# A decoder step in one kernel: query tiles of attention taken in pairs, a short and a long one together, instead of one after the other

## The chip, the core and the metric

The kernel runs on one core of a Trainium2 chip. The metric is the device time of one execution in microseconds (us). Engines are TensorE (matrix products; PE in the rows, its weight loads PEld), VectorE (DVE), ScalarE (ACT), GpSimd (POOL) and SyncE (SP, which issues most DMAs). Each engine executes its own list of instructions in the order of the program; semaphores tie the lists together.

## The reference

One inference step of a two-layer decoder, for a prompt of 1024 tokens and 8 samples of 4 tokens, width 1024, all in float32. The first layer joins a sparse attention (8 query heads, 2 key/value heads, head size 64) with a gMLP; the second is a gated linear recurrence. What matters here is the prompt's attention, with three branches that are summed under sigmoid gates:

```python
p_c = softmax(q . kc + bias)       # compressed: one key per block of 64 tokens
p_s = softmax(q . ks + bias)       # selected: 16 blocks of 64, all that are visible here
p_w = softmax(q . kw + bias)       # window: the last 512 keys and the query's own
o = g0 * (p_c @ vc) + g1 * (p_s @ vs) + g2 * (p_w @ vw)
y_nsa = o * silu(z)                # then one output projection with the gMLP's half
```

With 1024 tokens there are 16 blocks, so the selected branch sees every earlier key: query tile i (128 queries) has i + 1 blocks of 128 keys in it, and at most 5 in the window branch.

## The kernel before, in words

The stages are: norm and input projections (0 to 374 us of the span), the prompt's attention (375 to 663), the output projection with the second norm, the recurrent layer and its output projection. The samples' attention lies beside the input projections. Operands of products are split into a high and a low part (`*_hi`, `*_lo`, `*_hl`), so that a product of rounded operands keeps float32's precision.

The attention is a list of steps made by `attention_steps` (line 132), which TensorE, VectorE and ScalarE all walk through (ScalarE in the order of `act_order`, line 232). Its words:

- A *unit* is the scores of one query tile, branch and head: `("s", i, h)`, `("w", i, h)`, or `("c", i, 0)` for all heads of the compressed branch. TensorE computes it into one of two slots of PSUM (n % 2), so unit n waits until VectorE has read unit n - 2. VectorE adds the bias table and takes the row's minimum in one instruction (line 2386; the scores are negated), ScalarE takes the exponential with the row's sum (line 1298). The work grows with the keys: 128 (i + 1) for "s", up to 640 for "w".
- A *group* is the four heads that share a key/value head g: `(kind, i, g)`; there are 32. Its probabilities lie in one buffer for "s" and one for "w" (`probs`).
- A *block* is 128 keys of a group. TensorE turns the four heads' 128 x 128 probabilities (`turn`), ScalarE casts the high part out of PSUM (line 1306), VectorE subtracts it for the low part (line 2411), and TensorE multiplies both with the values (`values`), two blocks later in the list. All groups sum into one PSUM bank, so `copy_o` (ScalarE, line 1314) must empty it before the next group's first product.
- `back` turns a group's sum, VectorE multiplies it with gate / sum (line 2422), and GpSimd adds the branches into `acc` (`add_branches`, lines 1081 to 1099). `out` turns `acc` for the output projection.
- `c_turn` and `c_values` do the same for the compressed branch.

The tiles come in the order 0 to 7, in each the groups s0, w0, s1, w1. While a group's blocks are taken, the scores of the next group are issued, and after its last block, under `FEW`, those of the group after it too:

```python
for j, (kind, i, g) in enumerate(GROUPS):
    ...
        more = list(range(unit, last_unit(j + 1) + 1))
    ...
            take = -(-len(more) // max(1, nk - 1 - b))
```

GpSimd prepares the queries of tile i + 2 (`repeat_q`: two casts and a subtraction for each half, lines 1063 to 1067) between the two halves of tile i. SyncE loads the bias table in two halves of 512 columns just ahead of the attention (`load_bias`, line 835), and the output projection's weights after the scores that leave their place free. `FIRST_TILE` places the casts of the output projection's first tiles beside the last blocks.

## Time and profile before

| | us |
|---|---|
| Median of 3 runs (lowest to highest) | 1099.43 (1098.21 to 1100.27) |
| The profiled execution | 1097.4 |
| its span, first to last instruction | 1095.6 |
| from the first cast of a block to the end of attention | 381 to 661 |
| TensorE busy in the span | 1027.7 |
| VectorE busy in the span | 602.5 |
| ScalarE busy in the span | 451.2 |
| GpSimd busy in the span | 213.0 |

A busy TensorE is not TensorE at its peak: the ends of its instructions are modelled, and neighbours overlap. The granted clock is given as a share of 2.4 GHz; 0.50 is 1.2 GHz. "idle <-X" in a row means that the wait ahead of an instruction ended with X. A row of the windows has, for each engine, its busy us and in brackets its instructions, then the granted clock, the DMA's busy share and GB/s.

### The profile page before, as it was taken

Reading aid. Unit: us, or ns where it says so; the run is one execution under the profiler, and the core shown is the slowest. Engines: PE = TensorE matmul, PEld = TensorE weight load, DVE = VectorE, ACT = ScalarE, POOL = GpSimd, SP = SyncE. Lnnn points to the kernel's source line nnn. Section 1 sums busy time; section 2 is a strip of 40 time slices with the busy share of each in tenths; the row PEclk is TensorE's granted clock in tenths of the full one; section 3 lists DMA queues with packets and bytes.
Section 4 is the critical chain, followed back from the end, with each engine's and each line's share of the span. In section 5 each row is a group of like instructions: output and inputs, shape, how many; then the busy total and the mean of one; then the engine's idle time right before and its main releaser. Section 6 shows DMA issues by size and latency. Waiting matters only on the chain.

```text
span 1095.6 us, 15274 instructions
## 1 busy us (share of the span) xinstructions
PE 1027.7 (94%) x5833; PEld 893.6 (82%) x5833; DVE 602.5 (55%) x1164; ACT 451.2 (41%) x762; POOL 213.0 (19%) x297
## 2 busy tenths in 40 slices
PE   6999999999999877999998888999999999999997
PEld 5889879998999865778777776887988999997884
DVE  5544222232344356888888876444788655574213
ACT  5340110120212354777776671332286655553101
POOL 2210569000000423531231122001021111100000
PEclk9999999999999968999999999999999999999998
DMA  8661024114111400000000221322311111031222
GB/s 273 174 210 53 20 74 96 53 39 133 41 39 40 154 0 1 2 1 1 1 1 1 77 77 59 116 96 82 108 32 39 57 41 39 20 155 63 98 80 82
DMA packets 64567, 74.79 MB, mean 68 GB/s; under 512 B 13666, under 2 KB 48530, under 8 KB 64495
## 3 DMA queue, kind: packets, MB, share of 16 engines
q1 hardware_dynamic: 61902, 70.75, 20.7%
q0 software_dynamic: 2496, 3.04, 0.9%
q8 instruction: 47, 0.77, 0.3%
q14 instruction: 26, 0.21, 0.1%
q10 hardware_dynamic: 96, 0.03, 0.0%
HBM read 62.17 MB, written 16.34 MB: 72 GB/s over the span
## 4 chain that ended last, share of the span: by engine, by line
PE 74%; DVE 12%; ACT 5%; issue 5%; DMA 1%; POOL 1%; SPq 1%; DVEq 0%; ACTq 0%; POOLq 0%
PE ps L1464 68%; PE ps L1468 6%; DVE region_w L2386 3%; ACT p_hl L1306 2%; ACT region_w L1298 2%; DVE p_hl L2411 2%; DVE region_w L2512 1%; DVE region_w L2514 1%; DMA region_w<-in_w_in_a 1%; DVE w_outc_lo L2570 1%; ACT parts L1314 0%; DVE gated_w L2422 0%; DVE region_w L2531 0%; DMA region_w<-in_x_prompt 0%; DVE region_w L2525 0%
## 5 line engine op out<-in xcount | busy, mean ns | idle before, releaser
L1464 PE MATMUL ps<-hT_hi,w_fm_hl 128*128 128x352 f32 x768 | 153.7, 329 | 1.5 <-DVE region_w L2136 1.5
L1464 PE MATMUL ps<-h1T_hi,w_c_hl 128*128 128x352 f32 x768 | 149.9, 328 | 2.6 <-DVE h1T_lo L2442 1.5
L1464 PEld LDWEIGHTS ps<-h1T_hi,w_c_hl 128*128 128x128 f32 x768 | 129.0, 190 | 4.8 <-ACT region_w L1424 1.7
L1464 PEld LDWEIGHTS ps<-hT_hi,w_fm_hl 128*128 128x128 f32 x768 | 127.4, 190 | 3.7 <-issue 3.3
L1468 PE MATMUL ps<-ident,region_w 128*128 128x128 f32 (+1 forms) x696 | 107.9, 280 | 12.5 <-ACT region_w L1298 6.9
L1468 PEld LDWEIGHTS ps<-ident,region_w 128*128 128x128 f32 (+1 forms) x696 | 86.7, 145 | 37.9 <-DVE p_hl L2411 6.8
L2411 DVE TENSOR_TENSOR p_hl<-ps,p_hl 128x512 fp32r<-128x512 f32 x132 | 90.9, 689 | 46.3 <-ACT p_hl L1306 43.5
L1464 PE MATMUL ps<-p_hl,v_hl 128*128 128x512 f32 x264 | 95.8, 444 | 12.2 <-DVE p_hl L2411 8.8
L1306 ACT CAST p_hl<-ps 128x512 fp32r<-128x512 f32 x132 | 77.5, 587 | 70.9 <-PE ps L1468 69.9
L1298 ACT ACTIVATE region_w<-region_w,negm 128x640 f32<-128x640 f32 (+7 forms) x128 | 94.1, 738 | 5.2 <-DVE negm L2386 4.1
L2386 DVE CUSTOM_DVE_ANT_0 region_w<-ps,region_w 128x640 f32<-128x640 f32 (+7 forms) x128 | 88.4, 699 | 5.3 <-PE ps L1464 4.9
L1464 PE MATMUL ps<-h1T_lo,w_c_hl 128*128 128x352 f32 x384 | 83.4, 325 | 0.0
L1464 PE MATMUL ps<-hT_lo,w_fm_hl 128*128 128x352 f32 x384 | 81.8, 324 | 0.0
L1464 PE MATMUL ps<-k_hl,q_hh 128*128 128x512 f32 (+3 forms) x192 | 64.3, 390 | 16.4 <-DVE negm L2386 12.2
L1464 PE MATMUL ps<-w_tok_hi,hT_hi 128*128 128x512 f32 (+1 forms) x192 | 70.5, 374 | 0.0
L1207 ACT CAST w_fm_hl<-region_w 128x1024 fp32r<-128x1024 f32 x16 | 16.8, 1049 | 130.1 <-DMA region_w<-in_w_in_a 130.1
L1464 PE MATMUL ps<-w_tok_hi,hT_lo 128*128 128x512 f32 (+1 forms) x192 | 68.1, 360 | 0.0
L1464 PE MATMUL ps<-w_tok_lo,hT_hi 128*128 128x512 f32 (+1 forms) x192 | 67.8, 359 | 0.0
L1464 PEld LDWEIGHTS ps<-h1T_lo,w_c_hl 128*128 128x128 f32 x384 | 65.8, 189 | 0.0
L1464 PEld LDWEIGHTS ps<-hT_lo,w_fm_hl 128*128 128x128 f32 x384 | 65.5, 189 | 0.0
L1464 PEld LDWEIGHTS ps<-p_hl,v_hl 128*128 128x128 f32 x264 | 42.6, 195 | 22.6 <-DVE p_hl L2411 13.8
L1464 PE MATMUL ps<-w_outa_hi,ya_hl 128*128 128x512 f32 x224 | 60.9, 393 | 0.1
(341 smaller groups left out, 1803.2 us busy)
## 6 DMA issues: line engine op xcount, KB each, us to landing
region_w<-in_x_prompt SPq DMA_DIRECT2D x16, 512.0 KB, 3.8
region_w<-in_w_in_c SPq DMA_DIRECT2D x16, 512.0 KB, 3.9
region_w<-in_w_in_a SPq DMA_DIRECT2D x12, 512.0 KB, 3.8
rel_rows_dram<-rel_line_dram SPq DMA_DIRECT2D x8, 576.0 KB, 12.6
region_y<-in_w_in_a SPq DMA_DIRECT2D x8, 512.0 KB, 6.0
region_y<-in_cache_nsa SPq DMA_DIRECT2D x16, 256.0 KB, 3.0
region_w<-rel_rows_dram SPq DMA_DIRECT2D x16, 256.0 KB, 5.1
region_w<-in_w_out_a SPq DMA_DIRECT2D x2, 2048.0 KB, 7.6
```

The source lines that it names most:

```text
L1207: nc.scalar.copy(w_fm_hl[n % 2][:, 0], w_fm[n % 2]).then_inc(wf_hi, 1)
L1298: nc.scalar.activation(buf, buf, ACT.Exp, bias=negm[:, n % 16:n % 16 + 1], scale=-1.0, accum_out=sums[:, i % 2, b, h:h + 1]).then_inc(prob ...
L1306: nc.scalar.copy(p_hl[:, f % 2, 0, :], ps[:, 4 + k % 3, :]).then_inc(p_hi, 1)
L1464: return nc.tensor.matmul(out, l, r, start=start, stop=stop, skip_group_check=True)
L1468: return nc.tensor.transpose(out, x, ident[0:k, 0:k])
L2386: v.tensor_tensor_reduce(buf[:, 0:cols], src, bias[:, h, SEQ - cols:SEQ], 1.0, 3e38, ALU.add, ALU.min, m).then_inc(logits_ready, 1)
L2411: v.tensor_tensor(p_hl[:, f % 2, 1, :], bank, p_hl[:, f % 2, 0, :].bitcast(F32), ALU.subtract).then_inc(bank_empty, 1)
L2512: v.scalar_tensor_tensor(out=outp, in0=xin[:, k:k + SEQ], scalar=w, in1=outp, op0=ALU.mult, op1=ALU.add)
L2514: e = v.scalar_tensor_tensor(out=outs_, in0=xin_s[:, :, k:k + NNEW], scalar=w, in1=outs_, op0=ALU.mult, op1=ALU.add)
L2570: v.tensor_tensor(w_outc_lo[:, k, :], w_outc[:, k, :], w_outc_hi[k].bitcast(F32), ALU.subtract).then_inc(woc_lo, 1)
```

## The change

The tiles are taken in pairs, a short and a long one: 3 and 4, 0 and 7, 1 and 6, 2 and 5. Of each pair the groups come as steps: s of both tiles, w of both, for key/value head 0, then for head 1, so every s step has nine blocks and a w step six to nine. The scores of the whole next step are spread over the blocks of both groups, by the keys that they have, not by their number. The short tile's probabilities get buffers of their own (`wins`, `region_m`, `region_g`, which the attention doesn't need otherwise), as do its sums (`samp_x`) and its compressed output. GpSimd repeats the queries of the next pair, half by half, after the selected branch's sums and ahead of the rest. The bias table's two loads become 640 and 384 columns. The first tiles' casts of the output projection stand at other blocks.

```diff
+PAIRS = [(3, 4), (0, 7), (1, 6), (2, 5)]
 def attention_units():
     units = []
-    for i in range(PT):
-        units.append(("c", i, 0))
+    for short, long in PAIRS:
         for g in range(KVH):
-            units += [(kind, i, g * HPG + c) for kind in "sw" for c in range(HPG)]
+            for kind in "sw":
+                units += [(kind, i, g * HPG + c) for i in (short, long) for c in range(HPG)]
+                if (kind, g) == ("w", 0):
+                    units.append(("c", short, 0))
+                if (kind, g) == ("s", 1):
+                    units.append(("c", long, 0))
-GROUPS = [(kind, i, g) for i in range(PT) for g in range(KVH) for kind in "sw"]
+GROUPS = [(kind, i, g) for pair in PAIRS for g in range(KVH) for kind in "sw" for i in pair]
...
+    for both in range(len(GROUPS) // 2):
+        blocks = [(j, b) for j in (2 * both, 2 * both + 1) for b in range(key_cols(*GROUPS[j][:2])[0] // P)]
...
+        end = unit
+        if 2 * both + 3 < len(GROUPS):
+            end = last_unit(2 * both + 3) + 1
...
+        total, given = sum(width(n) for n in range(unit, end)), 0
+        for t, (j, b) in enumerate(blocks):
+            while unit <= last_unit(j):
+                steps.append(("scores", unit))
...
             steps.append(("turn", (j, b)))
             waiting.append((j, b))
...
+            while unit < end and given * (len(blocks) - 1) < total * (t + 1):
+                steps.append(("scores", unit))
+                given += width(unit)
+                unit += 1
+            if t == len(blocks) - 1 and unit < len(units):
+                steps.append(("scores", unit))
+                unit += 1
             one_block()
...
-                c0 = SEQ // 2 * (1 - half)
+                c0, n = ((SEQ - WCOLS, WCOLS), (0, SEQ - WCOLS))[half]
...
+            for p, (short, long) in enumerate(PAIRS):
+                for g in range(KVH):
+                    add_selected(short, g)
+                    add_selected(long, g)
+                    if p + 1 < len(PAIRS):
+                        pool.wait_ge(acc_s, of_kind["s", long, g] + 1)
+                        repeat_q(PAIRS[p + 1][0], g)
+                        repeat_q(PAIRS[p + 1][1], g)
+                        pool.wait_ge(q_lo, q_order.index((PAIRS[p + 1][1], g)) + 1)
+                    add_others(short, g)
+                    if (p + 1, g + 1) == (len(PAIRS), KVH):
+                        first_parts()
+                    add_others(long, g)
```

How the lists of instructions move, at the three places that the prediction speaks of. First ScalarE from tile 0 to tile 1 before. `CAST p_hl<-ps` is a block's cast, `COPY parts<-ps` is `copy_o`, `ACTIVATE region_w,sums` with 128 or 256 keys the exponentials of units of tile 0 or 1, `lc` those of a compressed unit:

```order
L1298 ACTIVATE region_w,sums<-region_w,negm 128x128 x4
L1314 COPY parts<-ps 128x512
L1306 CAST p_hl<-ps 128x512
L1293 ACTIVATE lc<-lc 128x8x4
L1298 ACTIVATE region_w,sums<-region_w,negm 128x256 x4
L1314 COPY parts<-ps 128x512
L1306 CAST p_hl<-ps 128x512
```

After the change, where tile 0's scores (128 keys, in `wins`) stand beside tile 4's blocks:

```order
L1347 ACTIVATE wins,sums<-wins,negm 128x128
L1363 COPY parts<-ps 128x512
L1355 CAST p_hl<-ps 128x512
L1347 ACTIVATE wins,sums<-wins,negm 128x128 x3
L1347 ACTIVATE region_w,sums<-region_w,negm 128x1024
L1355 CAST p_hl<-ps 128x512 x2
L1347 ACTIVATE region_w,sums<-region_w,negm 128x1024
L1355 CAST p_hl<-ps 128x512
```

Before, four exponentials stand between one block's cast and the next, group after group. Now the first of tile 0's four stands one cast ahead of the other three, these have one of 1024 keys (tile 7's first) with them, and then come casts of tiles 3 and 4 with one exponential between them, or none.

Next, ScalarE where a long tile begins: tile 7 before, whose fourth exponential of 1024 keys is the first of these rows' exponentials, and whose first block is the second cast:

```order
L1306 CAST p_hl<-ps 128x512
L1298 ACTIVATE region_w,sums<-region_w,negm 128x1024
L1306 CAST p_hl<-ps 128x512
L1298 ACTIVATE region_w,sums<-region_w,negm 128x640
L1314 COPY parts<-ps 128x512
L1306 CAST p_hl<-ps 128x512
L1298 ACTIVATE region_w,sums<-region_w,negm 128x640
```

After the change, the third and fourth of the same exponentials and what follows them; `region_m` holds tile 0's first unit of the window branch, and tile 7's first block is the last cast:

```order
L1347 ACTIVATE region_w,sums<-region_w,negm 128x1024
L1355 CAST p_hl<-ps 128x512 x2
L1347 ACTIVATE region_w,sums<-region_w,negm 128x1024
L1355 CAST p_hl<-ps 128x512 x2
L1347 ACTIVATE region_m,sums<-region_m,negm 128x128
L1363 COPY parts<-ps 128x512
L1355 CAST p_hl<-ps 128x512
```

Before, the fourth exponential stands directly ahead of the cast of the group's first block. Now two casts, an exponential of tile 0 and a copy stand between them.

Last, GpSimd. Before, in one tile, the sums of a half (`acc`), then a repeat of queries (`q_hh`, `q_l`) for a later tile; a second repeat of the same three rows follows, and then the sums of the other half:

```order
L1091 TENSOR_TENSOR acc<-region_q 128x256
L1094 TENSOR_TENSOR acc<-acc,region_q 128x256
L1097 TENSOR_TENSOR acc<-gated_w,acc 128x256
L1099 TENSOR_TENSOR acc<-gated_w,acc 128x256
L1063 CAST q_hh<-region_q 64x512
L1065 CAST q_hh<-region_q 64x512
L1067 TENSOR_TENSOR q_l_65<-region_q,q_hh 64x512
```

After the change, in the pair of tiles 0 and 7 (`samp_x` holds the short tile's sum, `acc` the long one's):

```order
L1127 TENSOR_TENSOR samp_x<-region_q 128x256
L1127 TENSOR_TENSOR acc<-region_q 128x256
L1100 CAST q_hh<-region_q 64x512
L1102 CAST q_hh<-region_q 64x512
L1104 TENSOR_TENSOR q_l_65<-region_q,q_hh 64x512
L1100 CAST q_hh<-region_q 64x512
L1102 CAST q_hh<-region_q 64x512
L1104 TENSOR_TENSOR q_l_65<-region_q,q_hh 64x512
L1136 TENSOR_TENSOR samp_x<-samp_x,region_q 128x256
L1139 TENSOR_TENSOR samp_x<-gated_w,samp_x 128x256
L1141 TENSOR_TENSOR samp_x<-gated_w,samp_x 128x256
```

The two repeats moved from behind a half's finished sums to a place ahead of them: between the first add of both tiles and the remaining three of the short one.

## Rows read from the trace of the kernel before

**Rows 1.** The page, part 1: busy us (share of the span) and instructions of each engine.
```profile
PE 1027.7 (94%) x5833; PEld 893.6 (82%) x5833; DVE 602.5 (55%) x1164; ACT 451.2 (41%) x762; POOL 213.0 (19%) x297
```

**Rows 2.** The blocks' tile: duration ns min/median/max, first and last start us.
```profile
L1306 ACT CAST p_hl<-ps x132: 565/587/608, 381.0 to 659.5; 128x512 fp32r<-128x512 f32 x132
```

**Rows 3.** Windows of attention: tiles 0, 1, 2, 7, all tiles, tiles 3 to 6.
```profile
380.96:405.28 24.32, 19.18 (x81) 15.53 (x80) 14.46 (x62) 11.98 (x43) 1.45 (x2) 0.61 0.00 0
...
405.28:435.31 30.03, 20.31 (x107) 16.20 (x107) 17.39 (x56) 14.60 (x46) 12.98 (x18) 0.89 0.00 1
...
435.31:461.43 26.12, 23.48 (x140) 18.36 (x139) 23.51 (x71) 19.09 (x50) 14.40 (x19) 1.00 0.01 1
...
616.40:661.10 44.70, 37.22 (x224) 29.57 (x222) 35.40 (x67) 32.28 (x59) 10.78 (x12) 1.00 0.26 95
...
380.96:661.10 280.14, 241.70 (x1424) 195.90 (x1423) 224.00 (x552) 189.78 (x425) 80.33 (x102) 0.95 0.04 16
...
461.43:616.40 154.97, 141.51 (x876) 116.24 (x875) 133.25 (x299) 111.83 (x231) 40.71 (x53) 1.00 0.00 1
```

**Rows 4.** Waits, tiles 0 and 1 (381 to 435): total us, times, longest.
```profile
PE ps L1464 <- DVE negm L2386: 10.6, 7, 2.9
```

**Rows 5.** Waits, tiles 3 to 6 (461 to 616).
```profile
PE ps L1468 <- ACT region_w L1298: 5.6, 6, 1.4
...
PE ps L1468 <- POOL acc L1099: 3.2, 4, 1.1
```

**Rows 6.** Timeline of TensorE at the start of tile 7: start, us, what.
```profile
615.73 0.63 PE L1468 MATMUL ps<-ident,region_w 128*128 128x128 f32 x4 [1.38 <-ACT region_w L1298]
```

**Rows 7.** Groups in attention, scores; behind the bar busy us, mean ns, then idle time ahead.
```profile
L2386 DVE CUSTOM_DVE_ANT_0 region_w<-ps,region_w 128x512 f32<-128x512 f32 x16 | 10.8, 681 | 0.0
...
L2386 DVE CUSTOM_DVE_ANT_0 region_w<-ps,region_w 128x128 f32<-128x128 f32 x16 | 4.4, 288 | 2.9 <-PE ps L1464 2.5
...
L2376 DVE TENSOR_TENSOR lc<-ps,region_w 128x8 f32<-128x8 f32 (+7 forms) x16 | 2.6, 204 | 0.1
```

**Rows 8.** Timeline of GpSimd: an add of a sum, then one repeat of queries.
```profile
406.39 0.74 POOL L1099 TENSOR_TENSOR acc<-gated_w,acc 128x256 f32<-128x256 f32 x1
...
407.20 0.60 POOL L1063 CAST q_hh<-region_q 64x512 fp32r<-64x512 f32 x1
...
407.86 0.61 POOL L1065 CAST q_hh<-region_q 64x512 fp32r<-64x512 f32 x1
...
408.55 1.26 POOL L1067 TENSOR_TENSOR q_l<-region_q,q_hh 64x512 fp32r<-64x512 f32 x1
```

**Rows 9.** Windows of 2 us at the bias loads.
```profile
364.00:366.00 2.00, 2.00 (x14) 2.00 (x14) 0.00 (x0) 0.00 (x0) 0.00 (x0) 1.00 0.94 308
...
372.00:374.00 2.00, 2.00 (x15) 2.00 (x14) 0.00 (x0) 0.00 (x0) 1.86 (x3) 1.00 1.05 404
...
374.00:376.00 2.00, 1.67 (x13) 1.43 (x11) 0.35 (x1) 1.51 (x2) 1.79 (x4) 1.00 0.92 346
```

**Rows 10.** Windows after the start, with the granted clock (PEclk).
```profile
376.00:378.00 2.00, 0.39 (x4) 0.38 (x4) 1.71 (x7) 1.22 (x3) 1.87 (x3) 1.00 0.00 1
...
380.00:400.00 20.00, 16.34 (x62) 13.44 (x61) 10.25 (x47) 8.34 (x30) 0.00 (x0) 0.50 0.00 0
...
400.00:402.00 2.00, 1.62 (x12) 1.29 (x10) 1.25 (x5) 1.25 (x4) 0.47 (x1) 0.97 0.00 0
```

**Rows 11.** Timeline of TensorE in tile 6: turns of two blocks, one score between.
```profile
572.71 0.60 PE L1468 MATMUL ps<-ident,region_w 128*128 128x128 f32 x4
...
574.41 0.60 PE L1468 MATMUL ps<-ident,region_w 128*128 128x128 f32 x4
```

**Rows 12.** Timeline of the tail: GpSimd's casts and adds, TensorE's output products.
```profile
653.58 5.00 POOL L1079 CAST w_outa_hi<-region_w 128x1024 fp32r<-128x1024 f32 x4
...
670.78 1.58 POOL L1097 TENSOR_TENSOR acc<-gated_w,acc 128x256 f32<-128x256 f32 x1 [7.65 <-DVE gated_w L2422]
...
664.22 4.84 PE L1464 MATMUL ps<-w_outa_hi,ya_first 128*128 128x512 f32 x16
```

More of the change, by code:

```diff
@@ L126, in key_cols @@
     return (i + 1 - first) * P, first * P
-FEW = 2
 Z_LAG = 3
 def attention_steps():
-    steps = [("split_q", 0)] + [("scores", n) for n in range(1 + HPG)]
-    soon = [[2, ("c_turn", 0)], [3, ("c_values", 0)]]
-    unit = 1 + HPG
+    units = attention_units()
+    steps = [("scores", n) for n in range(HPG)]
+    soon = []
+    unit = HPG
     waiting = []
@@ L176, in attention_steps @@
             waiting.append((j, b))
-            take = -(-len(more) // max(1, nk - 1 - b))
-            for n in more[:take]:
-                steps.append(("scores", n))
-            more = more[take:]
-            if b == nk - 1 and j + 2 < len(GROUPS):
-                few = key_cols(*GROUPS[j + 1][:2])[0] // P <= FEW
-                end = last_unit(j + 2) if few else min(unit, last_unit(j + 2))
-                steps += [("scores", n) for n in range(unit, end + 1)]
-                unit = max(unit, end + 1)
+            while unit < end and given * (len(blocks) - 1) < total * (t + 1):
+                steps.append(("scores", unit))
+                given += width(unit)
+                unit += 1
+            if t == len(blocks) - 1 and unit < len(units):
+                steps.append(("scores", unit))
+                unit += 1
             one_block()
@@ L448, in build @@
         acc = sb("acc", [P, 512])
-        acc_c = view(region_q, 6 * TOK + TILES * P + P, 512)
+        acc_c_of = [view(region_q, 6 * TOK + TILES * P + P + 512 * j, 512) for j in range(2)]
         parts = sb("parts", [P, D])
@@ L627, in build @@
         bank_use = bank_uses(steps)
+        ends = [last_unit(j) for j in range(len(GROUPS))]
+        group_at = {x: j for j, x in enumerate(GROUPS)}
+        c_unit = {i: units.index(("c", i, 0)) for i in range(PT)}
+        c_order = [i for p in PAIRS for i in p]
+        q_order = [(i, g) for p in PAIRS for g in range(KVH) for i in p]
+        of_kind = {(kind, i, g): n for k in "sw" for n, (kind, i, g) in enumerate(x for x in GROUPS if x[0] == k)}
         turn_order = [x for x in steps if x[0] == "turn"]
@@ new lines, in add_selected, with add_others @@
+            def add_selected(i, g):
+                pool.wait_ge(bank_empty, bank_use["back", group_at["s", i, g]] + 1)
+                if pair_of(i):
+                    pool.wait_ge(turned, bank_use["out", PAIRS[pair_of(i) - 1][is_long(i)]] + 1)
+                pool.tensor_tensor(sum_of(i, g), gated[0][:, :, 0], gated[0][:, :, 1], ALU.add).then_inc(acc_s, 1)
+            def add_others(i, g):
+                a = sum_of(i, g)
+                ac = acc_c_of[is_long(i)][:, g * 256:(g + 1) * 256].rearrange("p (c d) -> p c d", c=HPG)
+                n = of_kind["w", i, g]
+                pool.wait_ge(acc_s, of_kind["s", i, g] + 1)
@@ L2362, in _ @@
                         dve.wait_ge(probs_ready, n - 15)
-                    if kind == "c" and i == PT // 2:
+                    if (kind, i, h) == ("s", PAIRS[1][0], 0):
                         dve.wait_ge(bias_in[1], 16 * HEADS)
                     if kind == "c":
-                        if i >= 1:
-                            dve.wait_ge(turned, bank_use["c_turn", i - 1] + 1)
-                            dve.wait_ge(logits_ready, n - 16)
+                        if i != c_order[0]:
+                            before = c_order[c_order.index(i) - 1]
+                            dve.wait_ge(turned, bank_use["c_turn", before] + 1)
+                            dve.wait_ge(logits_ready, c_unit[before] + 1)
+                            if i < before:
+                                v.memset(lc[:, :, cols:], 0.0)
                         m0 = 14 - 2 * i
```

156 lines of the change are left out of this document (74 added, 82 removed).

## The prediction

> **What bounds the kernel now.** I read four views, in this order. First the busy times of the page: TensorE carries 94% of the span, VectorE 55% [rows 1]. That mean hides the stages, so the second view cuts the attention stage by query tile. A block is a 128 x 512 piece of probabilities that is turned, cast, split and multiplied with the values; 132 are cast by ScalarE, the first at 381.0 us and the last at 659.5 [rows 2]. I cut the stage where ScalarE casts the first block of each tile [rows 3]. It lasts 280.14 us. Tiles 0 and 1 hold 12 of the 132 blocks and take 24.32 and 30.03 us; tiles 3 to 6 together take 154.97. The reader is to see VectorE in these rows: it is busy 133.25 of 154.97 us in tiles 3 to 6, a share of 0.86, and 31.85 of 54.35 us in tiles 0 and 1, a share of 0.59. The long tiles run near what VectorE and TensorE together can carry; the short ones wait.
>
> The third view, the waits, says for what. In the first two tiles TensorE's matmuls of scores wait 10.6 us in 7 waits for VectorE's minimum of an earlier score [rows 4], the longest of 2.9 us: four scores stand between two blocks, two score slots exist, and VectorE's next score stands behind a block that ScalarE hasn't cast because it is busy with four exponentials. In the long tiles that wait is gone from the list; what is left there is the turn of a group's first block waiting for the exponentials of that group, 5.6 us in 6 waits, and the turn of the summed output waiting for GpSimd, 3.2 us in 4 [rows 5]. The fourth view, the timeline at the start of tile 7, shows one of these: the turn at 615.73 waited 1.38 us for an exponential [rows 6].
>
> **The change part by part.** No arithmetic is removed: blocks, scores, casts and sums keep their counts, apart from three small fills of the compressed scores, which I cost like VectorE's other instructions on that tile, 0.2 us each [rows 7], hidden in VectorE's idle time. What changes is who stands next to whom.
>
> *Tiles 0 and 1 lose a stretch of their own.* Their 12 blocks, 32 scores and 8 sums now stand among the blocks of tiles 7 and 6. At the long tiles' share their VectorE work takes 31.85 / 0.86 = 37.0 us instead of 54.35: **-17.3**. Tile 2 ran at 0.90 already and I give it nothing. Bounds: tile 7, whose last ten blocks have no scores beside them, ran at 35.40 of 44.70, 0.79, which gives -14; tile 2's 0.90 gives -19 [rows 3].
>
> *Waits at group boundaries.* Before, the last score of an s group stands one or two turns ahead of its first turn. Now a step's scores are issued through the whole step ahead, the short group's first, and from the second step on at least three turns lie between. The 5.6 us go: **-5.6**, bounds -5.6 and 0.
>
> *Bursts come back in small.* A short tile's scores weigh little by their keys, so three or four of them fall between two blocks six times (tiles 0 and 1, both kinds). The waits of rows 4 give 10.6 / 7 = 1.5 us for one; two of these bursts are three scores of 128 keys, for which VectorE needs 0.288 us each [rows 7]. I take half the price, 0.75 x 6: **+4.5**, bounds 0 and +9.
>
> *GpSimd's queue.* The repeats of the next pair's queries now stand between the sums of the selected branch and the rest of the sums of the same group. One repeat is 0.60 + 0.61 + 1.26 us, about 2.7 with its gaps, and an add 0.73 to 0.74, about 0.8 with its gap [rows 8]: from the gated product of the long group on, 0.8 + 2 x 2.7 + 3 x 0.8 = 8.6 us until the short tile's sum is ready. TensorE's turn of that sum waits in line, with every later block behind it. For the pair 0 and 7 the turn comes some two and a half blocks after that product, for 1 and 6 some four; at about 1.7 to 2 us a block they wait some 4 and 1 to 3 us. For tile 3 six blocks lie between, and the last pair has nothing to repeat. I take **+5**, bounds 0 (the stall is caught up by work that piles up elsewhere) and +7. VectorE's own wait for the sum of the short window group, ahead of the long one's product, has six blocks of room or more (11 us and more against 8.6).
>
> *The start.* Four scores of 512 keys replace a compressed score and four of 128 keys ahead of the first turn; 4 x (0.681 - 0.288) = 1.6 us more on VectorE, less the compressed score's three to four small instructions of 0.2 us [rows 7]: **+1**. The first half of the bias loads has 640 instead of 512 of 1024 columns. The 16 loads move from about 364 to 376 us at 308 to 404 GB/s, so 5/8 of them have landed by about 372; VectorE begins only 0.35 us ahead of 376, because it waits for ScalarE [rows 9]. That cover hides it; if it were gone, the whole transfer ends at 376, so at most 1 us would be owed. The second half is first needed in tile 0, a pair later.
>
> *The clock.* Between the last projection and the first block TensorE has little to do, busy 0.39 of 2 us at 376, and the granted clock then falls to 0.50, which is 1.2 GHz. From 380 to 400 it stays there, with TensorE busy 16.34 of 20 us, and is 0.97 after [rows 10]. The same gap stands ahead of the new order. A block with one score of 640 keys, TensorE without a pause, takes 574.41 - 572.71 = 1.70 us [rows 11], so 3.40 at 1.2 GHz, against a mean of about 271 / 132 = 2.05 that I forecast: each us at 1.2 GHz costs 0.40. But at 1.2 GHz the new order keeps TensorE full at once, with nine blocks and wide scores queued, so I take 5 us of it: **+2**, bounds 0 and 28 us (what the old order shows in all) or +11. The Trainium skill (TensorE: Matmul & The Clock Gate, What's actually happening) says "the default state is throttled, and activity releases the throttle". The trace agrees with it, 0.50 up to 400 and 0.97 after it.
>
> *The tail.* The last step has eight blocks without scores beside them, three of the short group and five of the long; before there were ten such blocks. One gated product and one output product more fall into it on VectorE, some 1.7 us, into a stretch with idle time: **+1**, bounds 0 and 2. GpSimd's five casts of output weights now follow the short group's sums; the first is needed only behind the last blocks and the first output products, which take 4.84 us; four of the casts take 5.00 us, so they are covered. In the rows, GpSimd's adds double, to 1.58 us, while VectorE splits weights from SBUF [rows 12]. The Trainium skill (SBUF — State Buffer, SBUF: two separate sides) calls the port pair that VectorE and GpSimd share an exclusive lock, taken also by a VectorE operation with two SBUF inputs. The trace agrees with it at that place, and by it the moved casts would stretch beside VectorE's splits and delay the second one by about 1 us, so the sum would be 1 us higher.
>
> **The sum:** -17.3 - 5.6 + 4.5 + 5 + 1 + 2 + 1 = -9.4 us. The profiled execution took 1097.4 us, of which 1095.6 are span, so it would take 1088.0. The median of the runs, 1099.43, stands 2.0 above it; I forecast **1090 us**.
>
> **The rivals.** *VectorE becomes the plain bound.* If the mixed order lets it run at 0.90 throughout, as in tile 2, the stage takes 224.00 / 0.90 = 248.9 us [rows 3], 31 less, and the run 1068. For it: that share was reached with half a dozen small instructions among the blocks. Against it: bursts, and the blocks without scores, which remain. Chance 0.12.
>
> *No gain worth measuring.* Bursts and GpSimd's stalls cost their upper prices and the tail its own: -17.3 - 5.6 + 9 + 7 + 1 + 2 + 2 = -1.9, 1097.5. For it: TensorE executes in order, and each stall in it holds up every block behind. Against it: stalls of one engine in the long tiles were partly made good by the others' backlog. Chance 0.14.
>
> *Slower: the clock stays at 1.2 GHz.* If the work after the start has pauses enough that the clock doesn't come back, each us costs 0.40. The gain is gone from (9.4 + 2) / 0.40 = 28 us on; held for 45 us, to where tile 1 ran before, the cost is 18 instead of 2 and the run takes 1106. For it: the old order stayed there for 20 us although TensorE was busy four fifths of them [rows 10]. Against it: waits of up to 2.9 us for a score [rows 4] broke that stretch again and again, and the new first pair has no such burst. Chance 0.08.
>
> **How the numbers follow.** The forecast has 0.66, the rivals 0.12, 0.14 and 0.08. Around the forecast the bounds of the terms leave some -22 to -3; the range 1074 to 1100 holds that, most of the second rival and the near side of the first. About 0.2%, or 2.2 us, can be told from no change here. Faster by more: 0.66 + 0.12 and a little of the second rival, 0.80. Within it: 0.09. Slower: the third rival and the worst of the second, 0.11.
>
> **What would show it.** After the change: the stretch from first to last block some 270 us, with VectorE's share near 0.83 in each pair; no stretch like tiles 0 and 1; the wait of turns for exponentials near zero; TensorE's wait for GpSimd's sum 5 us or more, at the outputs of tiles 0 and 1; granted clock below full for well under 20 us. Wrong it would be if the pair 3 and 4 runs at 0.50, if the bursts cost over 1.5 us each, or if the time after the last block changes by more than 2 us.

## The result, and the profile after the change

| | before | after |
|---|---|---|
| Median (lowest to highest, 6 runs each), us | 1098.82 (1095.68 to 1102.19) | 1108.49 (1107.05 to 1112.23) |
| The profiled execution; its span | 1097.4; 1095.6 | 1108.0; 1106.3 |
| First to last cast of a block | 380.96 to 659.53: 278.57 | 384.38 to 668.66: 284.28 |
| From the last cast to the end of the span | 436.07 | 437.64 |

The ratio is 1.0085 (95% interval 1.0059 to 1.0111): the change makes the kernel slower by 0.85%, where I had forecast 1090 us and a range that ended at 1100. Of the 10.7 us between the two spans, 5.7 lie among the blocks, 1.6 behind them and 3.4 ahead of the first cast.

The page's first part shows nothing of it; every engine is as busy as in [rows 1], within 7 us:

```profile
PE 1034.7 (94%) x5833; PEld 898.4 (81%) x5833; DVE 604.0 (55%) x1167; ACT 451.7 (41%) x762; POOL 215.2 (19%) x297
```

The windows by pair (3 and 4, 0 and 7, 1 and 6, 2 and 5, then all four), cut where the first block of a pair is cast, answer to [rows 3]:

```profile
384.38:461.16 76.78, 67.71 (x392) 54.28 (x392) 62.19 (x152) 53.60 (x119) 20.17 (x26) 0.97 0.00 1
461.16:539.82 78.66, 63.64 (x348) 51.48 (x348) 53.91 (x140) 43.81 (x104) 21.52 (x28) 0.87 0.00 1
539.82:608.17 68.35, 59.79 (x359) 49.47 (x359) 54.24 (x141) 45.52 (x106) 21.65 (x28) 0.95 0.00 1
608.17:668.66 60.49, 55.55 (x334) 44.81 (x333) 49.79 (x123) 45.72 (x96) 10.45 (x13) 0.98 0.19 70
384.38:668.66 284.28, 246.68 (x1428) 200.03 (x1427) 220.13 (x556) 188.66 (x425) 73.79 (x95) 0.94 0.04 16
```

The reader is to see two things. The pair 2 and 5 does what I had hoped for (60.49 us, against 67.69 for the two tiles before); the pair 0 and 7 takes 78.66 us where tiles 0 and 7 took 67.45, with VectorE busy only 53.91 of them (0.69). And the granted clock of that pair is 0.87: the chip went back to 1.2 GHz in the middle of the attention, where the kernel before stood at 1.00 from tile 2 on.

TensorE's waits between the first and the last cast (total us, times, longest) say what came in:

```profile
PE ps L1517 <- POOL samp_x L1141: 14.7, 3, 6.7
PE ps L1513 <- DVE negm L2438: 9.4, 17, 1.5
...
PE ps L1517 <- POOL acc L1141: 1.9, 2, 1.6
```

The turn of a group's first block no longer waits for exponentials there ([rows 5] had 5.6 us in tiles 3 to 6). The turns of finished sums wait 16.6 us for GpSimd in its stead. And the wait for an earlier score's minimum, 10.6 us in 7 waits in [rows 4], is still there, in smaller pieces: 9.4 us in 17 (over all its blocks the kernel before had 12.0 in 11).

The longest of the three, in the timeline of GpSimd, VectorE and TensorE (start, us, what) at the output of tile 0:

```profile
527.50 0.69 DVE L2474 TENSOR_TENSOR region_q<-ps,coef 128x512 f32<-128x512 f32 x1
528.27 0.73 POOL L1127 TENSOR_TENSOR acc<-region_q 128x256 f32<-128x256 f32 x1 [15.39 <-DVE region_q L2474]
529.06 0.61 POOL L1100 CAST q_hh<-region_q 64x512 fp32r<-64x512 f32 x1
...
533.18 1.26 POOL L1104 TENSOR_TENSOR q_l<-region_q,q_hh 64x512 fp32r<-64x512 f32 x1
534.52 0.72 POOL L1136 TENSOR_TENSOR samp_x<-samp_x,region_q 128x256 f32<-128x256 f32 x1
...
536.12 0.72 POOL L1141 TENSOR_TENSOR samp_x<-gated_w,samp_x 128x256 f32<-128x256 f32 x1
536.99 1.09 PE L1517 MATMUL ps<-ident,samp_x 128*128 128x128 f32 x4 [6.75 <-POOL samp_x L1141]
```

From the gated product to the last add it is 536.84 - 528.19 = 8.65 us, the 8.6 of the prediction to the tenth. But the turn was due at 536.99 - 6.75 = 530.24, 2 us after the product and not four. The same wait is 4.92 us at tile 1 and 3.05 at tile 3, where I had expected none. At the outputs of tiles 0 and 1 the granted clock falls to 0.50 during the wait and stays there for 10 and 7 us; here are the windows:

```profile
532.00:540.00 8.00, 3.01 (x12) 2.74 (x13) 1.31 (x4) 0.18 (x1) 5.15 (x7) 0.54 0.00 0
...
604.00:611.00 7.00, 5.66 (x21) 5.09 (x22) 2.33 (x6) 1.77 (x4) 1.80 (x3) 0.52 0.00 0
```

Another stretch of 7 us, at 461, stands behind the wait at tile 3's output, and one at 498 behind waits for VectorE of 1.3 us and less; runs below show that these two don't hang on GpSimd alone. At the start, by contrast, the low clock lasted 7 us, not 20 as in [rows 10].

### The profile page after: what moved, and what is told of

It reads as the page before. It is cut to its first block, busy times and chain, and to the rows that moved or that the text cites. A ratio compares the mean times of both kernels' runs of the same rounds, so it can differ in the third digit from the quotient of the medians.

```text
span 1106.3 us, 15307 instructions
## 1 busy us (share of the span) xinstructions
PE 1034.7 (94%) x5833; PEld 898.4 (81%) x5833; DVE 604.0 (55%) x1167; ACT 451.7 (41%) x762; POOL 215.2 (19%) x297
## 4 chain that ended last, share of the span: by engine, by line
PE 71%; DVE 13%; issue 7%; ACT 4%; POOL 3%; DMA 1%; SPq 1%; DVEq 0%; POOLq 0%; ACTq 0%
PE ps L1513 66%; PE ps L1517 5%; DVE region_w L2438 2%; DVE p_hl L2463 2%; ACT p_hl L1355 1%; DMA region_w<-in_w_in_a 1%; DVE region_w L2564 1%; DVE region_w L2566 1%; ACT wins L1347 1%; DVE w_outc_lo L2622 1%; ACT region_w L1347 0%; POOL q_l L1104 0%; DVE coef L2471 0%; DVE region_w L2583 0%; DVE wins L2438 0%
## 5 line engine op out<-in xcount | busy, mean ns | idle before, releaser
L1513 PE MATMUL ps<-p_hl,v_hl 128*128 128x512 f32 x264 | 98.2, 454 | 12.1 <-DVE p_hl L2463 8.2
L1517 PE MATMUL ps<-ident,region_w 128*128 128x128 f32 (+1 forms) x536 | 83.0, 280 | 3.6 <-DVE region_w L2071 1.9
L1517 PEld LDWEIGHTS ps<-ident,region_w 128*128 128x128 f32 (+1 forms) x536 | 67.0, 145 | 21.7 <-issue 3.9
L1513 PEld LDWEIGHTS ps<-p_hl,v_hl 128*128 128x128 f32 x264 | 43.8, 200 | 22.9 <-DVE p_hl L2463 14.6
L1347 ACT ACTIVATE region_w<-region_w,negm 128x640 f32<-128x640 f32 (+3 forms) x64 | 58.3, 911 | 5.6 <-DVE negm L2438 5.0
L2438 DVE CUSTOM_DVE_ANT_0 region_w<-ps,region_w 128x640 f32<-128x640 f32 (+3 forms) x64 | 58.6, 916 | 2.2 <-PE ps L1513 2.2
## 6 DMA issues: line engine op xcount, KB each, us to landing
rel_rows_dram<-rel_line_dram SPq DMA_DIRECT2D x8, 576.0 KB, 12.5
```

The costliest lines, as they stand in the source:

```text
L1347: nc.scalar.activation(buf, buf, ACT.Exp, bias=negm[:, n % 16:n % 16 + 1], scale=-1.0, accum_out=sums[:, i % 2, b, h:h + 1]).then_inc(prob ...
L1513: return nc.tensor.matmul(out, l, r, start=start, stop=stop, skip_group_check=True)
L1517: return nc.tensor.transpose(out, x, ident[0:k, 0:k])
L2438: v.tensor_tensor_reduce(buf[:, 0:cols], src, bias[:, h, SEQ - cols:SEQ], 1.0, 3e38, ALU.add, ALU.min, m).then_inc(logits_ready, 1)
```

## The experiments

All medians are in us; in each table the kernel before was run on the same chip as its rows. "Blocks" is the time from the first to the last cast of a block in the profiled execution, which leaves out the stages ahead, whose length differs by up to 5 us from one execution to the next in code that no kernel here touches. Where runs of the two tables are compared, the chips differ, and the difference of the ratios is given beside that of the medians.

| run | median | ratio to before, 95% interval | blocks |
|---|---|---|---|
| before | 1099.34 | | 278.57 |
| the change | 1108.49 | 1.0085 (1.0059 to 1.0111), own runs of before | 284.28 |
| e1, sums first | 1094.72 | 0.9944 (0.9923 to 0.9966) | 270.34 |
| e2, output turn later | 1091.93 | 0.9918 (0.9893 to 0.9943) | 269.09 |
| e3, sums first, spread by number | 1074.38 | 0.9773 (0.9753 to 0.9793) | 252.50 |
| e4, sums first, tail | 1092.85 | 0.9934 (0.9916 to 0.9952) | 270.58 |

| run | median | ratio to before, 95% interval | blocks |
|---|---|---|---|
| before | 1098.32 | | |
| e5, spread by number, repeats between | 1086.90 | 0.9884 (0.9858 to 0.9911) | 262.49 |
| e6, sums first, exponentials apart | 1090.11 | 0.9928 (0.9899 to 0.9956) | 267.77 |
| e7, sums first, two scores at most | 1084.21 | 0.9868 (0.9843 to 0.9892) | 259.99 |
| e8, e3 with output turn and tail | 1068.99 | 0.9715 (0.9688 to 0.9741) | 247.52 |

**e1.** GpSimd's repeats behind the sums, the rest as in the change:

```diff
                     add_selected(long, g)
-                    if p + 1 < len(PAIRS):
-                        pool.wait_ge(acc_s, of_kind["s", long, g] + 1)
-                        repeat_q(PAIRS[p + 1][0], g)
-                        repeat_q(PAIRS[p + 1][1], g)
-                        pool.wait_ge(q_lo, q_order.index((PAIRS[p + 1][1], g)) + 1)
                     add_others(short, g)
...
                     add_others(long, g)
+                    if p + 1 < len(PAIRS):
+                        pool.wait_ge(acc_ready, of_kind["w", long, g] + 1)
+                        repeat_q(PAIRS[p + 1][0], g)
+                        repeat_q(PAIRS[p + 1][1], g)
+                        pool.wait_ge(q_lo, q_order.index((PAIRS[p + 1][1], g)) + 1)
```

> The changed kernel with one thing moved: GpSimd repeats the next pair's queries behind the sums of both tiles of the half, no longer between the first add and the rest. Theory A (GpSimd's place in the order is the whole loss): in the changed kernel TensorE's turns of a finished sum waited 19.2 us for GpSimd (before: 4.3), and the granted clock was at 1.2 GHz for some 34 us among the blocks, nearly all of it right behind those waits. Both should go: the waits under 4 us, low clock among the blocks only at the start (some 7 us), and the time 1108.5 - 15 - 10 = about 1084, 1.4% under the kernel before. Theory B (the pairing itself loses: bursts of short scores and a VectorE at its limit): the waits go, but VectorE or the score slots take their place, and the time stays at 1102 or above. Between the two, 1090 to 1100 would say that both have a part.

Measured: 1094.72, 13.8 us less than the change; among the blocks 13.9. TensorE's waits for GpSimd there fell from 16.6 to 8.3 us, not under 4, and the stretches at 1.2 GHz among the blocks from 35.6 to 14.7 us, the start with them. Those at the outputs of tiles 0 and 1 are gone; the one at 461 stands as it was, 7 us long, behind a wait for GpSimd of 2.6 us, and the one at 498 is halved. The window of 532 in e1:

```profile
532.00:540.00 8.00, 7.09 (x48) 5.96 (x47) 5.62 (x16) 5.93 (x17) 1.11 (x2) 1.00 0.00 0
```

So GpSimd's place cost that much and turned a gain into a loss, but it is not the whole: theory A said 1084, theory B 1102 or above, and both had a part.

**e2.** The other way round the same wait: the order of GpSimd as in the change, the turn of the sum later.

```diff
-                soon.append([4, ("out", i)])
+                soon.append([4 if i in PAIRS[-1] else 8, ("out", i)])
```

> The changed kernel with GpSimd's order kept, but the turn of a finished sum placed eight blocks behind the end of its group instead of four (not in the last pair). Theory A as far as it says that TensorE loses by standing at that turn: four blocks more are some 7 us of room, so the waits for GpSimd at the outputs of tiles 3, 0 and 1 (3.1, 6.8 and 4.9 us) go, and the time falls to 1086 to 1092; VectorE may still be slowed beside GpSimd's repeats. If instead GpSimd's late sums hold up VectorE's next product as well (it waits for the sum before), the wait only moves there and the time stays above 1100. Theory B: no change beyond 3 us.

Measured: 1091.93. No turn of a sum waits for GpSimd among the blocks any more, and VectorE doesn't wait for GpSimd in its stead, though TensorE waits longer for VectorE's splits, 10.5 us where it was 5.7. GpSimd's list is word for word that of the change, and yet the gain of e1 is there, with 3 us more. That it is TensorE's standing at that turn that cost, and not GpSimd's order or work as such, is shown. The stretches at 1.2 GHz at 461 and 498 are still there, 7 us each, without any wait for GpSimd. The row of the wait for splits, and the window of 461:

```profile
PE ps L1513 <- DVE p_hl L2463: 10.5, 15, 1.9
...
461.00:467.00 6.00, 6.00 (x21) 5.09 (x22) 1.89 (x6) 3.67 (x11) 0.00 (x0) 0.50 0.00 1
```

**e3.** e1 with the scores spread by their number:

```diff
     def width(n):
-        kind, i, _ = units[n]
-        return P if kind == "c" else key_cols(kind, i)[0]
+        return P
```

> As the run with the sums ahead of the repeats, with the next step's scores spread over the blocks by their number instead of by their keys: four short scores no longer fall between two blocks, but the eight wide ones of the long tile come closer together, up to two between two blocks. If bursts of short scores cost what I gave them (0.75 us at each of six places), this is up to 4 us faster than the run with the sums first. If VectorE's work per block sets the pace, spreading by keys is the better balance and this is 2 to 6 us slower. Equal within 1.5 us would say that the spread doesn't matter.

Measured: 1074.38, 20.3 us less than e1, where I allowed 4; among the blocks 17.8. This is the larger half of the loss, and the run beats the kernel before by 2.3%. Where it comes from is seen at one place in the two traces. In e1, with three short scores and a long one behind one turn (the timeline; ScalarE, VectorE and TensorE at the first blocks of tile 3's window group):

```profile
440.28 0.59 ACT L1355 CAST p_hl<-ps 128x512 fp32r<-128x512 f32 x1 [1.61 <-PE ps L1517]
441.92 0.33 PE L1513 MATMUL ps<-k_hl,q_hh 128*128 128x128 f32 x1 [1.28 <-DVE negm L2438]
444.31 0.59 ACT L1355 CAST p_hl<-ps 128x512 fp32r<-128x512 f32 x1
444.79 0.42 ACT L1347 ACTIVATE wins<-wins,negm 128x128 f32<-128x128 f32 x1
...
445.95 1.14 ACT L1347 ACTIVATE region_w<-region_w,negm 128x1024 f32<-128x1024 f32 x1
447.08 0.57 ACT L1355 CAST p_hl<-ps 128x512 fp32r<-128x512 f32 x1
447.76 0.69 DVE L2463 TENSOR_TENSOR p_hl<-ps,p_hl 128x512 fp32r<-128x512 f32 x1 [2.07 <-ACT p_hl L1355]
447.96 0.59 ACT L1355 CAST p_hl<-ps 128x512 fp32r<-128x512 f32 x1 [0.30 <-PE ps L1517]
```

And the same blocks in e3, with one score behind each turn (ScalarE's casts alone):

```profile
435.27 0.59 ACT L1355 CAST p_hl<-ps 128x512 fp32r<-128x512 f32 x1 [1.63 <-PE ps L1517]
436.61 0.60 ACT L1355 CAST p_hl<-ps 128x512 fp32r<-128x512 f32 x1
437.99 0.59 ACT L1355 CAST p_hl<-ps 128x512 fp32r<-128x512 f32 x1 [0.39 <-PE ps L1517]
439.53 0.59 ACT L1355 CAST p_hl<-ps 128x512 fp32r<-128x512 f32 x1 [0.56 <-PE ps L1517]
```

The first three casts are 6.80 us apart in e1 (440.28 to 447.08) and 2.72 in e3 (435.27 to 437.99). The row of waits shows 1.28 us of this; the rest is that the third score holds up the values of the block before, these the next turn, and then four exponentials the next cast (five, the expectation of a later run says, which counts one too many), while VectorE has nothing to split. In these two stretches it is busy 3.33 of 6.80 us in e1, and 1.57 of 2.72 in e3 (windows; the third number pair is VectorE's):

```profile
440.28:447.08 6.80, 5.24 (x31) 4.19 (x30) 3.33 (x10) 4.23 (x13) 0.88 (x2) 1.00 0.00 0
...
435.27:437.99 2.72, 2.42 (x19) 2.05 (x17) 1.57 (x5) 2.33 (x7) 0.89 (x2) 1.00 0.00 0
```

The four casts of w3.1 take 10.49 and 6.09 us to the next group in all. From ScalarE's casts one can add up the places: this one gives 4.4 us, the four groups of tile 0 (one block each, up to the long tile's first cast) 16.59 against 7.69, those of tile 1 17.84 against 13.51. Together they are 17.6; the other groups come out even, as tile 2's gain 2.5 us and those of tiles 4 to 6 lose 3.9. Part of the 17.8 is the clock: e3 stood 7.0 us at 1.2 GHz among the blocks, e1 14.7, which at the prediction's 0.40 per us is an estimated 3 us.

**e4.** e1 with one of VectorE's instructions moved in the tail:

```diff
-              ((31, 1), ("woa_hi", 2)), ((31, 2), ("woa_lo", 0)), ((31, 2), ("woa_hi", 3)), ((31, 3), ("ya_lo", 1)),
-              ((31, 4), ("woa_lo", 1))]
+              ((31, 1), ("woa_hi", 2)), ((31, 2), ("woa_lo", 0)), ((31, 2), ("woa_hi", 3)), ((31, 4), ("woa_lo", 1))]
...
-    out[at + 1:at + 1] = [("out_first", k) for k in range(4)] + [("woa_lo", k) for k in range(2, 5)]
+    out[at + 1:at + 1] = [("out_first", k) for k in range(4)] + [("ya_lo", 1)] + [("woa_lo", k) for k in range(2, 5)]
```

> As the run with the sums ahead of the repeats, with one of VectorE's instructions moved: the low part of the second tile's output operand (it waits for GpSimd's cast, which now stands behind the short tile's sum) goes behind the last blocks' splits. In the changed kernel VectorE waited 2.1 us there, then took 2.0 us beside GpSimd's cast, and the last two blocks' products and the copy stood behind it; TensorE waited 2.5 us and ran 7 us at 1.2 GHz. If that is what the tail lost, this run is 2 to 5 us faster than the one with the sums first, all of it behind the last block. If the tail is bound by GpSimd's casts and the last sum, nothing is gained (within 1 us).

Measured: 1092.85 against 1094.72. From the last cast to the end of the span it is 436.15 us against 439.14 in e1, so 3 us in the profiles and 1.9 in the medians, whose intervals overlap. A small gain at the place named, near the lower end of what was expected.

**e5.** The change with `width` as in e3 alone: the fourth corner.

> The changed kernel with GpSimd's order as it is (repeats between the sums) and the scores spread by number: the fourth corner of the square. If the two causes add, 1108.5 - 20.3 = 1088 (the sums first were worth 13.8 us, the spread by number 20.3 on top). If the wait for GpSimd shrinks because short scores no longer pile up ahead of it, it comes out lower, down to 1078; if the faster blocks run into GpSimd's chain sooner, it comes out higher, up to 1096.

Measured: 1086.90. With the spread by number, moving the repeats is worth 12.5 us (13.8 with the spread by keys); with the repeats between, the spread is worth 21.6 (20.3 with the sums first). The two causes add, in the medians, within 1.3 us. Among the blocks they do so less exactly: there moving the repeats is worth 10.0 us with the spread by number and 13.9 with that by keys. The clock tells the two apart: with waits of 6.2 and 4.8 us for GpSimd at the outputs of tiles 0 and 1 it falls there as in the change (519 and 584 in e5), but behind a wait of 2.4 us at tile 3's output, which ends at 455.3, it stays at 1.00:

```profile
455.00:461.00 6.00, 5.34 (x39) 4.73 (x40) 3.32 (x11) 3.80 (x11) 0.86 (x2) 1.00 0.01 1
```

**e6.** e1, and ScalarE takes at most two exponentials between two casts:

```diff
-            order += pending
-            pending = []
+            order += pending[:2]
+            pending = pending[2:]
```

> The run with the sums first (scores spread by keys), TensorE's and VectorE's lists as they were, but ScalarE takes at most two exponentials between two casts of blocks, the rest one turn later. In the trace of that run ScalarE took five exponentials in a row (444.8 to 447.1 us) while a finished turn waited for its cast. If the cost of a burst is this (theory: ScalarE's casts held up), most of the 17.8 us that the spread by number gained among the blocks come back here: 1080 to 1085. If it is TensorE waiting for a score slot (1.3 us in that burst), which this edit leaves, the time stays within 4 us of 1094.7.

Measured: 1090.11, 4.6 us less than e1, of which the blocks show 2.6; by the ratios it is 1.8, and their intervals overlap. A small gain at most, far from 1080 to 1085. That ScalarE's row of exponentials is the main price of a burst falls.

**e7.** e1, and never more than two scores behind a turn:

```diff
+            first = unit
-            while unit < end and given * (len(blocks) - 1) < total * (t + 1):
+            while unit < min(end, first + 2) and given * (len(blocks) - 1) < total * (t + 1):
```

> The run with the sums first, spread by keys, but never more than two scores behind one turn, in all engines' lists (the exponentials then follow in the same way). Theory of the slots: the third and fourth short score behind one turn are what costs, so this lies within 3 us of the spread by number (1074 to 1078, less what the chip's other stages differ). Theory of the balance: 30 turns with no score behind them (13 in the spread by number) leave VectorE idle and others with two overload it; then it gains less than half, 1085 or above. Against the run with the exponentials apart: a difference over 4 us is the price of the slots alone.

Measured: 1084.21, 10.5 us less than e1 (8.4 by the ratios), 10.35 among the blocks. Both theories have a half. e7 has ScalarE's casts and exponentials in the same counts between each other as e6, so the third and fourth score behind a turn cost some 7.8 us by the blocks that are not ScalarE's; TensorE's waits for a slot fall from 10.4 us in e6 to 6.1. The other 7.5 us, between e7 and e3, belong to what I had not priced at all: spread by keys, 30 turns of e7 have no score behind them and 30 have two; by number, 14 and 14. Most of the turns with two stand in the short tiles' groups, which are 8.9 us longer in e7 than in e3, and most of those with none in the long tiles', which are 1.4 us shorter. What is lost at the crowded turns is thus not made good at the empty ones; the two weren't tried apart.

**e8.** e3 with the tail of e4 and the turn of a sum two blocks later:

```diff
-                soon.append([4, ("out", i)])
+                soon.append([4 if i in PAIRS[-1] else 6, ("out", i)])
```

> A version meant to beat both: sums first, spread by number, the turn of a finished sum six blocks behind its group's end instead of four (not in the last pair), and the low part of the second tile's output operand behind the last blocks' splits. In the run with the spread by number TensorE still waited 7.1 us for GpSimd's sums inside the pairs and 2.6 in the tail; in the tail 2.1 us of VectorE. If these are still on the path, 1074.4 - 5 to 8 = 1066 to 1070. If VectorE is the plain bound by then (it is busy 0.89 of the time between first and last block there), the waits only come back elsewhere and the time is 1072 or above.

Measured: 1068.99, 0.9715 of the kernel before: it beats both kernels, by 29 and 39 us. Among the blocks it is 5.0 us shorter than e3, and 2.9 behind them; by the ratios, 6.4 in all. The two edits weren't tried apart on e3.

**e9, e10.** What bounds e8? e9 adds a small VectorE instruction for each block, e10 a transposition on TensorE; both do extra work that nothing uses.

```diff
                     v.tensor_tensor(p_hl[:, f % 2, 1, :], bank, p_hl[:, f % 2, 0, :].bitcast(F32),
                                     ALU.subtract).then_inc(bank_empty, 1)
+                    link(v.tensor_scalar(spare[:, :], vecT[:, VEC["lru_lambda"]:VEC["lru_lambda"] + KC], -1.0, None,
+                                         ALU.mult))
```

> The fastest version so far (sums first, spread by number, output turn later) with one small extra VectorE instruction behind every block's split (8 columns, 0.16 us by the rows of such ones, and waited for): 132 x 0.17 = some 22 us of VectorE work that nothing needs. VectorE is busy 216.0 of 247.5 us between first and last block there. Theory: VectorE is the plain bound now (the rival of 0.90 in the prediction): 1069 + 18 to 24 = 1087 to 1093. Rival: TensorE is (busy 234.4 of 247.5): VectorE's idle 31 us take a good part of it, and the time rises by less than 10 us.

```diff
-                    for c in range(HPG):
+                    for c in (0, *range(HPG)):
                         m = flip(ps[:, 4 + k % 3, c * P:(c + 1) * P], prob_rows(kind, i, c)[:, b * P:(b + 1) * P])
```

> The fastest version with one extra transposition of 128 x 128 for every block on TensorE (the first of the four done twice, into the same place): 132 x 0.15 = some 20 us of TensorE work that nothing needs. If VectorE is the plain bound, TensorE's queue takes it with little loss: below +8 us (1077). If TensorE is, the time rises by 15 to 20 us (1084 to 1089). Both this run and the one with more VectorE work dearer by over 12 us would say that the two are chained block by block and neither is covered by the other.

Measured, beside 1098.72 for the kernel before: e9 1091.24 (0.9933, 0.9906 to 0.9960), e10 1072.53 (0.9760, 0.9733 to 0.9787). The added work shows in the windows of the blocks; e9's, then e10's:

```profile
383.60:655.50 271.90, 242.13 (x1429) 191.69 (x1427) 244.72 (x685) 189.60 (x425) 72.92 (x95) 0.99 0.04 17
```

```profile
384.00:636.00 252.00, 243.49 (x1559) 204.10 (x1558) 216.73 (x557) 189.18 (x425) 74.01 (x95) 0.99 0.05 18
```

For comparison e8's:

```profile
385.55:633.07 247.52, 234.39 (x1428) 190.28 (x1427) 215.97 (x556) 188.72 (x425) 74.13 (x95) 0.99 0.05 18
```

What was added is read from the traces. The row of e9's instruction gives its least, median and greatest time in ns; the second row is a turn of five transpositions in e10:

```profile
L2465 DVE TENSOR_SCALAR spare<-vecT x132: 153/161/1079, 384.9 to 658.0; 128x8 f32<-128x8 f32 x132
...
447.44 0.71 PE L1516 MATMUL ps<-ident,region_w 128*128 128x128 f32 x5
```

The median is 0.161 us, but some took up to 1.08, and together the 132 are 30.6 us of VectorE's time, more than the 22 that were expected. The blocks grew by 24.4 and the median by 22.3 (23.9 by the ratios, as e8 ran on another chip). A turn of five transpositions takes 0.71 us where four take 0.60 [rows 11], and all rows of turns together grew by 14.2 us; the blocks grew by 4.5 and the median by 3.5 (4.9 by the ratios). So four fifths of what VectorE was given come out as time, and a third of what TensorE was given, though TensorE's row is busy 0.95 of e8's time and VectorE's 0.87. VectorE is the nearer bound of the attention in e8: busy on TensorE is not work at its peak. For the kernel before and the change this wasn't tried.

## Why the prediction was wrong

**The waits removed were there to be had.** I took 17.3 us for tiles 0 and 1 and 5.6 for the boundaries off. The waits of turns for exponentials did go. e3 keeps the pairs and takes away most of the two additions (7.1 us of waits for GpSimd remain): its blocks take 252.50 us against 278.57, 26.1 less, where those two terms alone say 22.9. The two terms weren't tried one by one. VectorE's share there is 217.16 / 252.50 = 0.86, the very share of [rows 3] for tiles 3 to 6 that the estimate was built on:

```profile
380.13:632.63 252.50, 234.38 (x1428) 191.11 (x1427) 217.16 (x556) 189.06 (x426) 73.95 (x95) 0.99 0.05 18
```

**First failed step: "I take half the price, 0.75 x 6: +4.5".** That bursts cost was right, their size was not: the six places with three scores or more cost 10.4 us among the blocks (e1 against e7), over twice the term and past its upper bound. And I put at nothing, without a reason, that the turns beside them become uneven, some with two scores and some with none: that is another 7.5 us (e7 against e3), 17.8 together and 20.3 in the median. The price of one burst I took from TensorE's own wait, 1.5 us in [rows 4], and halved it; the rows of e1 show 4 us at one burst of four, of which the list of waits has 1.28. The prediction had named a burst of over 1.5 us as a sign that it is wrong. A wait's length at the engine that waits is not its price when another engine, here VectorE, is nearer the bound (shown for e8) and is left without work.

**Second failed step: "I take +5, bounds 0 … and +7".** The chain of 8.6 us stands in the trace as worked out. The room ahead of the turn didn't: I reckoned blocks in TensorE's list at a mean 1.7 to 2 us from the list's place of the product. For tile 3, "six blocks lie between" came out as a wait of 3.05 us. In the changed kernel (timeline) the third row is the product, the last the turn that waits, the others are turns of blocks:

```profile
446.62 0.38 PE L1517 MATMUL ps<-ident,region_m 128*128 128x128 f32 x2
...
448.39 0.60 PE L1517 MATMUL ps<-ident,region_w 128*128 128x128 f32 x4
...
449.22 0.69 DVE L2474 TENSOR_TENSOR region_q<-ps,coef 128x512 f32<-128x512 f32 x1
...
451.14 0.60 PE L1517 MATMUL ps<-ident,region_w 128*128 128x128 f32 x4
...
459.56 0.63 PE L1517 MATMUL ps<-ident,samp_x 128*128 128x128 f32 x4 [3.05 <-POOL samp_x L1141]
```

The end of the product and the turn that waits are, but for the wait, 459.56 - 3.05 - 449.91 = 6.6 us apart, not six mean blocks of 11 us or more. Two of the six turns, at 446.62 and 448.39, had been done by TensorE before VectorE finished the product: TensorE was two blocks further in the list than VectorE. Four were left, from 451.14 on, at 1.65 us each. At tile 0 two of three were left and at tile 1 three of four, at 1.0 and 1.3 us each, with few scores or none behind them. The price in time was 13.8 us (e1) or 12.5 (e5 against e3).

**Third: the clock was priced only at the start.** There the +2 held: I took 5 us at 1.2 GHz, and of 6.8 us 4.9 lie behind the first cast. But the clock fell again later, for which I had nothing. Two of these stretches, at 532 and 604, go with the long waits for GpSimd: e1 and e2 don't have them, e5 has them again. Those at 461 and 498 go, at least in part, with the spread by keys: e2 has both without a wait for GpSimd, while spread by number there is none at the place of the second, and at that of the first none in e5 and 3.4 us in e3. In time, e1 has 8.3 us less of waits for GpSimd than the change and gained 13.9 among the blocks, so 5.6 us are left for the clock. It stood 20.9 us less at 1.2 GHz (35.6 against 14.7), of which 5.5 lie within the waits themselves; the other 15 at 0.40 per us, as the prediction had it, are an estimated 6. That split is worked out, not tried alone. The Trainium skill (TensorE: Matmul & The Clock Gate, What's actually happening) has throttling as the default state that activity lifts. The trace agrees with it at 532 and 604, where 0.50 comes during waits of 6.75 and 4.92 us; at 498 it comes without a wait over 1.3 us in the 30 us ahead of it.

**Small terms.** The start: the first cast comes 15.12 us behind GpSimd's first fill of the queries, 14.17 before, so +0.95 for a +1. The tail: 437.64 against 436.07 from the last cast on, +1.6 for a +1; e4 shows 3 us to be had there. The bias loads showed no wait. That the first cast came 3.4 us later is thus 1 us the change's; the rest stands ahead of the attention, where the granted clock was 0.83 from 30 to 40 us (1.00 before) in code that is the same. e10's first cast comes as late, at 383.96, without such a stretch; so what moves the first cast stays open, as does why that stretch fell in some executions and not in others.

**The rivals.** That VectorE becomes the plain bound, at 1068 us, is not what the change did. e8, which takes its two additions away, takes 1069.0, but that the figure is met so closely is in part luck: VectorE's share in e8 is 215.97 / 247.52 = 0.87 and not 0.90, and its work between the first and the last cast is 6.5 us less than the 222.50 before; 0.90 is reached in e9, with work added. "No gain" used both upper prices and came to 1097.5; the prices were higher still. "Slower" had the right sign by another mechanism: the clock fell in the middle of the attention and not at the start, and it was only a part of the loss. The range ended at 1100, though the upper bounds of the terms, taken together, come to some +16 us, or 1115; that several could be reached at once was left out of it.

## What to carry to other kernels

Before pricing a new wait or a burst, find the engine that bounds the stage, by adding a little useless work to one engine at a time, and price each by how long that engine is then without work; the waiting engine's own idle time can be a third of it, as at the burst in e1. Where two lists of instructions meet, count the room from where each engine really is when the other is done, not from the places in the list. Spread small work so that every step of the bounding engine has some; here, with two slots between the engines, that was by number rather than by size. Put preparation for later behind the sums that somebody waits for now, where it has a whole step of room, or let the one who waits come later (e2).

## What the runs showed that I had not expected

- TensorE busy 0.95 of a stage and still with room: 14.2 us of added transpositions cost 4.5 us among the blocks, 30.6 us of added VectorE work 24.4.
- A small VectorE instruction can be held up by GpSimd. In the change, a multiplication of 128x4 that takes 0.16 us elsewhere took 1.07 beside GpSimd's subtraction for the queries, and all 32 of them 7.5 us against 5.3 before. In e9, 34 of the 132 added instructions of 128x8 took over 0.25 us, and each of these overlaps an instruction of GpSimd; the 80 that overlap none are all shorter. The rows of the change:

```profile
493.39 1.28 POOL L1104 TENSOR_TENSOR q_l<-region_q,q_hh 64x512 fp32r<-64x512 f32 x1
...
493.62 1.07 DVE L2471 TENSOR_TENSOR coef<-inv,gates 128x4 f32<-128x4 f32 x1
```

- Two profiles of the same code ahead of the attention differ by some 5 us (first cast at 380.1 in e3, 385.6 in e8). Comparing the stage from its own first to last instruction was needed to see effects of 3 us.
